# Gates prepared ahead, modulation chunks summed by 32x32 turns, an expert table begun with early tiles, weights gathered per block

**Profiler page.** How to read it: one execution, slowest core, us unless ns; L and a number is a source line. 1 busy time by engine, 2 the same in 40 slices (tenths; PEclk the granted TensorE clock), 3 DMA queues, 4 the chain that set the end, 5 groups by cost and what they waited for, 6 DMA issues and landing times. The chain is left out here.

```text
span 3975.5 us, 45903 instructions
## 1 busy us (share of the span) xinstructions
PE 3741.8 (94%) x18108; PEld 1997.1 (50%) x18108; DVE 1737.1 (44%) x2905; ACT 952.4 (24%) x1981; POOL 458.2 (12%) x348
## 2 busy tenths in 40 slices
PE   6999999999799699999977999999898999999999
PEld 3554444555455444444435457876655444444444
DVE  2479998655455100000012334555353343343246
ACT  2311111544122122222113312222243311111001
POOL 0032231311210211010111111211000000000000
PEclk8979999999899799999986999999899999999999
DMA  4213232121645489898956222222113111111434
GB/s 172 74 35 119 77 138 81 30 61 36 219 146 194 166 335 335 330 341 328 342 201 236 90 71 88 94 81 86 52 35 116 41 43 43 43 43 43 130 109 158
DMA packets 294008, 533.04 MB, mean 134 GB/s; under 512 B 24132, under 2 KB 103060, under 8 KB 291518
## 3 DMA queue, kind: packets, MB, share of 16 engines
q1 hardware_dynamic: 272574, 472.17, 34.3%
q0 software_dynamic: 11952, 43.52, 2.7%
q10 hardware_dynamic: 9296, 14.75, 1.0%
HBM read 462.67 MB, written 67.72 MB: 133 GB/s over the span
## 5 line engine op out<-in xcount | busy, mean ns | idle before, releaser
L561 PE MATMUL ch_side<-aT,space 128*128 128x512 f32 x896 | 391.9, 596 | 0.0
L1738 DVE TENSOR_SCALAR ex_y<-ex_y,ex_entry 128x1024 f32<-128x1024 f32 x32 | 41.1, 1284 | 639.7 <-PE ex_y L1658 639.7
L561 PEld LDWEIGHTS ch_side<-aT,space 128*128 128x128 f32 x896 | 168.9, 191 | 213.2 <-issue 210.5
L1642 PE MATMUL ex_a<-space,ex_xT 128*128 128x512 f32 x512 | 228.5, 600 | 6.2 <-ACT ex_xT L1709 6.2
L2962 PE MATMUL en_bank<-en_h,en_up 128*128 128x512 f32 x528 | 233.8, 593 | 0.0
L1658 PE MATMUL ex_y<-aT,ex_actT 128*128 128x512 f32 x512 | 227.9, 599 | 0.7 <-ACT ex_actT L1721 0.7
L1642 PE MATMUL ex_b<-space,ex_xT 128*128 128x512 f32 x512 | 225.0, 593 | 0.0
L2124 PE MATMUL mx_duo<-mx_chunks,mx_region 128*128 128x512 f32 x384 | 183.6, 635 | 0.0
L667 DVE MAX8 ch_best<-ch_score 128x8 f32<-128x384 f32 (+5 forms) x192 | 171.6, 894 | 6.1
L668 DVE MATCH_REPLACE8 ch_score<-ch_best,ch_score 128x384 f32<-128x384 f32 (+5 forms) x192 | 168.1, 875 | 0.0
L1642 PEld LDWEIGHTS ex_a<-space,ex_xT 128*128 128x128 f32 x512 | 98.5, 193 | 130.3 <-issue 130.3
(11 more groups left out here) (536 smaller groups left out, 5900.2 us busy)
## 6 DMA issues: line engine op xcount, KB each, us to landing
space<-exp_w SPq DMA_DIRECT2D x64, 2048.0 KB, 12.6
aT<-exp_w SPq DMA_DIRECT2D x32, 2048.0 KB, 13.9
en_up<-w_down SPq DMA_DIRECT2D x132, 256.0 KB, 3.6
space<-w_ada SPq DMA_DIRECT2D x12, 2048.0 KB, 8.3
mx_x<-proj_padded SPq DMA_DIRECT2D x96, 256.0 KB, 3.6
space<-ada_w SPq DMA_DIRECT2D x8, 2048.0 KB, 14.1
aT<-w_in SPq DMA_DIRECT2D x7, 2048.0 KB, 8.6
proj<-ch_out ACTq DMA_DIRECT2D x56, 256.0 KB, 2.0
```

The source lines that it names most:

```text
L561: last = nc.tensor.matmul(side_ps[i % 2][:, 0:width], hT[:, k, t * P:(t + 1) * P], by[:, k, 0:width], start=k == 0, stop=k == KD - 1)
L1642: last = nc.tensor.matmul(ps[:, :], xT[b][:, k, :], w13[b][s][:, k, :], start=k == 0, stop=k == KD - 1)
```

**Starting point.**

| | before |
|---|---|
| median of 3 runs | 3973.13 us (3967.18 to 3975.65) |
| profiled execution | 3977.49 us |
| span of its trace | 3975.5 us |
| TensorE matmul busy | 3741.8 us, 94% of the span |
| VectorE busy | 1737.1 us, 44% |
| ScalarE busy | 952.4 us, 24% |
| GpSimd busy | 458.2 us, 12% |
| mean granted TensorE clock | 0.947 of full |

**Computes.**

```python
c_act = silu(c)
mod = matmul(c_act, ada_w) + ada_b              # the second block has such a mod of its own
proj = matmul(h, w_in); (..., g_fox, g_dsa) = split(proj)
merged = (sigmoid(g_fox + b_gate[:D]) * matmul(out_fox, w_proj_fox)
        + sigmoid(g_dsa + b_gate[D:]) * matmul(out_dsa, w_proj_dsa))
x = x + gt1 * matmul(merged, w_out)
h2 = rmsnorm(x, norm2_g) * (1.0 + sc2) + sh2
# experts: 32 in 4 groups; the best group of a token, its best two experts
weights = (g_w[:, None] * top_p).reshape(-1)
order = argsort(expert); tok = order // 2; xs = h2[tok]
y = ragged_dot(silu(ragged_dot(xs, w1)) * ragged_dot(xs, w3), w2)
y = y * weights[order][:, None]
x = x + gt2 * segment_sum(y, tok)
```

**Patch.**

1. **Gates.** `choose` loads the gate bias, GpSimd adds it to each gate tile between ScalarE's copy and the store, and SyncE stores those tiles; the weighing of modulation chunks on GpSimd is woven between these additions. `attending` loads the gates of tiles 0 and 1 and the whole of `w_out`, whose second half it held back until the last unit was weighted and now asks for when the last unit is scored. `joining` adds no bias, and TensorE starts with three merges before the first turn.
2. **Modulation of the second block.** Each chunk, with one accumulator, is turned by 32x32 squares and reduced on VectorE; four matmuls at the end sum all chunks.
3. **Table.** VectorE, not GpSimd, writes `picks`; those of the first six tiles, and their blocks, are written and multiplied ahead of the last two tiles. Half of the last `hT` is written by VectorE.
4. **Weights.** The product that placed the weights in the table is gone. GpSimd stores them to memory, and `experts` gathers 128 of them per block.

```diff
@@ choose
+                if i in gates:
+                    sp.wait_ge(biased, gates.index(i) + 1)
+                    sp.dma_start(rows(g.d["proj1"])[:, t, c:c + CH], out[i % OUTS][:, :]).then_inc(stored[i % OUTS], 16)
...
+            def add_bias(i):
...
+                pool.wait_ge(side_copied, i + 1)
+                TT(out[i % OUTS][:, :], out[i % OUTS][:, :], gate_bias[:, c:c + CH], ALU.add).then_inc(biased, 1)
+            for i in range(NT, len(tasks)):
+                if i in gates:
+                    add_bias(i)
+                n, step = divmod(i - NT, 7)
+                if 1 <= step <= 4 and n < len(vectors):
+                    weigh(n, step - 1)
@@ attending
+            sp.dma_start(gate[0], gate_v[:, 0, :]).then_inc(g.first_gates[0], 16)
...
-            sp.dma_start(w_out[0], out_v[:, :, 0:CH]).then_inc(g.out_loaded[0], 16)
-            sp.wait_ge(weighted, U)
-            sp.dma_start(w_out[1], out_v[:, :, CH:D]).then_inc(g.out_loaded[1], 16)
+            sp.dma_start(w_out[0][0], out_v[:, 0:4, 0:CH]).then_inc(g.out_loaded[0], 16)
+            for a in range(2):
+                sp.wait_ge(scored[a], U)
+            sp.dma_start(gate[1], gate_v[:, 1, :]).then_inc(g.first_gates[1], 16)
+            sp.dma_start(w_out[0][1], out_v[:, 4:8, 0:CH]).then_inc(g.out_loaded[0], 16)
+            for half in range(2):
+                sp.dma_start(w_out[1][half], out_v[:, 4 * half:4 * half + 4, CH:D]).then_inc(g.out_loaded[1], 16)
@@ joining, TensorE
-                for n in turns[t + 2]:
-                    pe.wait_ge(weighed, KD * (n + 1))
-                    row_columns(nc, logit_bank(t)[:, 64 + 4 * n:68 + 4 * n], acc[n % ACCS], ones[:, 0:1])
...
-            for t in range(NT):
-                merge(t, 0)
+            merge(0, 0)
+            merge(0, 1)
+            merge(1, 0)
+            flip_m(0)
+            for t in range(1, NT):
                 if t >= 2:
+                    merge(t, 0)
                     flip_x(t - 2)
                 merge(t, 1)
...
             logit(NT - 2)
+            count(0, bank[0][:, 0:EARLY * NE], slice(0, EARLY)).then_inc(counted, 1)
             flip_x(NT - 1)
-            count(0, bank[0][:, 0:EARLY * NE], slice(0, EARLY)).then_inc(counted, 1)
             logit(NT - 1)
...
+            for q in range(P // Q):
+                last = nc.tensor.matmul(bank[4][q * Q:(q + 1) * Q, 0:CHUNKS * CH // P], same_row[:, :], some, start=True, stop=True)
+            for n, columns in enumerate((range(2 * EARLY), range(2 * EARLY, 2 * NT))):
+                pe.wait_ge(picked, columns.stop)
+                pe.wait_ge(placed, n + 1)
+                for i in columns:
+                    last = nc.tensor.matmul(bank[3][:, 0:TABLE], picks[:, i, :], in_block[:, i, :], start=i == 0, stop=i == 2 * NT - 1)
+            last.then_inc(told, 1)
...
-            pe.wait_ge(weighted, 1)
-            for i in range(2 * NT):
-                last = nc.tensor.matmul(bank[4][:, 0:TABLE], picks[0][:, i, :], in_block[1][:, i, :], start=i == 0, stop=i == 2 * NT - 1)
-            last.then_inc(valued, 1)
@@ joining, VectorE
+                    V.transpose(acc_turned[:, :], to).then_inc(folded, 1)
+                    dve.wait_ge(folded, 2 * n + 1)
+                    V.tensor_reduce(parts[:, n, :], acc_turned[:, :].rearrange("p (b i) -> p b i", i=Q), AX, ALU.add).then_inc(folded, 1)
...
                 mix(t, 0)
-                weigh("first", t)
+                if t >= 1:
+                    weigh("first", t)
                 mix(t, 1)
+                if t == 0:
+                    weigh("first", t)
...
+            def pick_rows(tiles):
+                for t in range(tiles.start, tiles.stop):
+                    for j in range(2):
+                        TS(picks[:, 2 * t + j, :], rows_iota[:, :], row_at[:, t, j:j + 1], code[:, t, j:j + 1], ALU.is_equal, ALU.mult).then_inc(picked, 1)
@@ joining, GpSimd
+            pool.wait_ge(weighted, 1)
+            pool.dma_start(g.d["moe_w"][0:SLOTS, :].rearrange("(t p j) n -> p t (j n)", p=P, j=2), g.weight[:, :, :]).then_inc(g.moe_w_stored, 16)
@@ experts
+                    pool.indirect_dma_start(weight[b][:, :], None, g.d["moe_w"], bass.IndirectOffsetOnAxis(entry[b][:, 1:2].bitcast(U32), 0)).then_inc(weight_loaded[b], 16)
...
-                    dve.wait_ge(copied_s, i * 2 + (b + 1))
-                    nc.vector.tensor_scalar(y[b][:, :], y_ps[:, :], entry[b][:, 2:3].bitcast(F32), None, ALU.mult).then_inc(y_ready, 1)
+                    dve.wait_ge(weight_loaded[b], i * 16 + 16)
+                    nc.vector.tensor_scalar(y[b][:, :], y_ps[:, :], weight[b][:, :], None, ALU.mult).then_inc(y_ready, 1)
```

More of the change, by code:

```diff
@@ L529, in choose @@
         weighed, turned, one_set = g.sem("ch_weighed"), g.sem("ch_turned"), g.sem("ch_one_set")
+        gate_bias = sb("gate_bias", [P, 2 * D])
+        bias_loaded, biased = g.sem("ch_bias_loaded"), g.sem("ch_biased")
         first = TOPK // P
@@ L533, in choose @@
         turn_behind = {NT + 7 * n + 6: n for n in range(len(vectors))}
+        gate_at = lambda kind, n: columns[n] - C_GATE if kind == "column" and columns[n] >= C_GATE else None
+        gates = [i for i, (kind, n, t) in enumerate(tasks) if gate_at(kind, n) is not None]
         flat = lambda t, w: t[:, :, :].rearrange("p a b -> p (a b)")[:, 0:w]
@@ L599, in side @@
                 nc.scalar.copy(out[i % OUTS][:, 0:width], side_ps[i % 2][:, 0:width]).then_inc(side_copied, 1)
-                act.wait_ge(side_copied, i + 1)
-                act.dma_start(rows(g.d["proj1"])[:, t, c:c + width], out[i % OUTS][:, 0:width]).then_inc(stored[i % OUTS], 16)
+                if i not in gates:
+                    act.wait_ge(side_copied, i + 1)
+                    act.dma_start(rows(g.d["proj1"])[:, t, c:c + width], out[i % OUTS][:, 0:width]).then_inc(stored[i % OUTS], 16)
             i = 0
@@ L621, in _, with weigh @@
         def _(pool):
+            TT = nc.gpsimd.tensor_tensor
             nc.gpsimd.memset(one[:, :], 1.0).then_inc(one_set, 1)
[L623 to L634, removed]
+            def weigh(n, step):
+                if step == 0:
+                    pool.wait_ge(g.vector_loaded, 16 * (n + 1))
+                    TT(w_vector, w_vector, g.cT[:, 0:KD].unsqueeze(2).broadcast_to([P, KD, CH]), ALU.mult).then_inc(weighed, 1)
+                    return
+                pool.wait_ge(weighed, 4 * n + step)
+                if step < 3:
+                    half = KD >> step
+                    TT(w_vector[:, 0:half, :], w_vector[:, 0:half, :], w_vector[:, half:2 * half, :], ALU.add).then_inc(weighed, 1)
+                else:
+                    if n >= 2:
+                        pool.wait_ge(turned, n - 1)
+                    TT(row[n % 2][:, :], w_vector[:, 0, :], w_vector[:, 1, :], ALU.add).then_inc(weighed, 1)
+            def add_bias(i):
+                _, n, _ = tasks[i]
+                c = columns[n] - C_GATE
+                if i == gates[0]:
+                    pool.wait_ge(bias_loaded, 16)
+                pool.wait_ge(side_copied, i + 1)
[6 more added lines that the diff above has]
+                    weigh(n, step - 1)
         @block.vector
@@ L762, in _ @@
             w_proj, w_out = joining_weights(space, dsa)
+            gate = joining_gates(space)
+            gate_v = rows(g.d["proj1"])[:, :, C_GATE:C_GATE + 2 * D]
             sp.wait_ge(reduced, 2 * DSA)
@@ L1041, in joining_weights, with joining_gates @@
     w_proj = dsa[:, 0:2 * W // P * D].rearrange("p (s k n) -> p s k n", s=2, n=D)
-    w_out = [space[:, a * D:(a + 4) * D].rearrange("p (k n) -> p k n", n=CH) for a in (12, 0)]
+    w_out = [[space[:, a * D:(a + 2) * D].rearrange("p (k n) -> p k n", n=CH) for a in halves] for halves in ((12, 4), (0, 2))]
     return w_proj, w_out
+def joining_gates(space):
+    return [space[:, a * D:(a + 2) * D] for a in (14, 6)]
 def attentions(nc, g, x_dram, space, dsa, aT):
@@ L1079, in joining @@
         proj_loaded, out_loaded = g.proj_loaded, g.out_loaded
-        gate_bias, gate1 = sb("gate_bias", [P, 2, D]), sb("gate1", [P, D])
-        gate = [space[:, (4 + 2 * b) * D:(6 + 2 * b) * D].rearrange("p (s n) -> p s n", n=D) for b in range(2)]
+        gate1 = sb("gate1", [P, D])
+        gate = [a.rearrange("p (s n) -> p s n", n=D) for a in joining_gates(space)]
         merged, mT = [sb(f"merged{b}", [P, D]) for b in range(2)], [sb(f"mT{b}", [P, KD, P]) for b in range(2)]
@@ L1095, in joining @@
         m1, m2 = sb("m1", [P, NT]), sb("m2", [P, NT])
-        p1, weight = sb("p1", [P, NT]), sb("weight", [P, NT, 2])
+        p1, weight = sb("p1", [P, NT]), g.weight
         ahead, nblk_i = sb("ahead", [P, NT + 1, NE]), sb("nblk_i", [P, NE], I32)
@@ L1101, in joining @@
         rows_iota, blocks_iota, place, empty = sb("rows_iota", [P, P]), sb("blocks_iota", [P, TABLE]), sb("place", [P, 1]), sb("empty", [P, 1])
```

(107 more changed lines are left out.)

48 lines of the change are left out of this document (19 added, 29 removed).

**Outcome.** New time over old: 0.9899, so faster.

| | before | after |
|---|---|---|
| median | 3970.15 us of 4 runs | 3928.04 us of 4 runs (3924.66 to 3930.38) |
| profiled execution, span | 3977.49 us, 3975.5 us | 3928.56 us, 3926.7 us |
| TensorE matmul busy | 3741.8 us | 3702.7 us |
| VectorE busy | 1737.1 us | 1739.0 us |
| GpSimd busy | 458.2 us | 472.1 us |

The ratio of the times is 0.9899 (95% interval 0.9884 to 0.9913): 42.1 us less. The time lies in the stated range, 6 us from the forecast; 3 of these 6 us come from the kernel before, whose median was 3973.13 us over the three runs behind the forecast and is 3970.15 us with a fourth.

The account below looks back on a forecast made before the run. The prediction took TensorE to bound the kernel where the change acts; minus 17, 11, 9 and 4 and plus 2 us summed to minus 39, from 3973 to 3934 us, with a range of 3915 to 3960 us.

Parts of the forecast that it names:

- The one-column matmuls: In joining, the 96 row-column matmuls, all about 11.4 us, leave TensorE and VectorE takes their work: minus 11 us.
- The wait before the first turn: At the start of joining, biased gates and three merges ahead remove nearly all of TensorE's 20.31 us wait: minus 17 us.
- The 3 us expected to be lost to the next chunk: In joining, VectorE loading and weighing the first modulation chunks one after the other gives back some 3 us.
- The table: Behind joining's last tile, VectorE's picks and only the last two tiles' quarter left end the table product earlier: minus 9 us.
- Between the table and the first expert turn: After the table product, two row gathers and the weights' store replace the weight product and its wait: minus 4 us.
- The later stores of the gates: In choose, the gates' stores get one more step, costing some 2 us at the end: plus 2 us.
- The way to a slower kernel: In the experts, 128 tiny reads per block delay each of 32 blocks by 1.7 us: 3988 us; slower had chance 0.05.

**Why the prediction was right: its sum held, two of its terms were off against each other.**

The kernel became 42.1 us faster because TensorE lost work and waits in `joining`, the stage between attention and experts: from its first record to the first expert turn the traces have 45.4 us less. The largest part, 22.9 us, is the removal of the 96 one-column matmuls that summed the modulation chunks, and half of that is TensorE's clock: with them put back alone the kernel took 3952.2 us instead of 3928.0, and with dense matmuls of about the same busy time in their place 3935.4 us.

- **The one-column matmuls, forecast at minus 11 us, measured at minus 22.9.** This term was mis-sized: it counted their records alone. With them put back, their records took 11.1 us and the stretch grew by 22.2 us. The trace of before already held the rest. Behind them the first logits took 3.61 us at a granted clock of 0.50, and each next projection 8.4 to 8.8 us; without them these take 1.87 and 7.11 us at 1.00. Contention for memory is no explanation, since the DMA engines were as busy beside the fast projection (1.01) as beside the slow one (0.90).
- **The wait before the first turn, forecast at minus 17 us, measured at minus 15.5.** The size was right and the reason half right. The prediction gave the gain to gates biased ahead and a turn behind three merges. With those two gates loaded and biased late in the changed kernel, only 2.1 us came back. The 20.31 us wait of before was ended by the first modulation chunk, weights of a side job: it landed at 1025.5 us, was weighed on VectorE until 1031.5 us between the two mixes of tile 0, and only then came the merged tile. Moving that chunk alone in the kernel before took 6.2 us from this stretch, not 15.5, since the first gate's load, GpSimd's bias and ScalarE's opening then set the turn. So neither part does it alone; what the third merge ahead of the turn adds was not run by itself, and how the rest divides stays open. The 3 us expected to be lost to the next chunk were seen, as a wait of 4.01 us. VectorE in the kernel before:

```profile
1025.49 0.49 DVE L1417 TENSOR_SCALAR jn_acc<-space,cT 128x512 f32<-128x512 f32 x1 [4.57 <-DMA space<-w_ada]
1026.01 5.48 DVE L1420 SCALAR_TENSOR_TENSOR jn_acc<-space,cT,jn_acc 128x512 f32<-128x512 f32 x7
...
1032.72 0.69 DVE L1393 TENSOR_TENSOR jn_merged<-space 128x512 f32<-128x512 f32 x1
```

- **The table, forecast at minus 9 us, measured at minus 9.8, by another course.** Only a quarter of the product was to be left at the end. In fact all 32 matmuls ran in one piece of 7.04 us, since the blocks of the first six tiles were ready only at 1266.5 us, and those of the last two before TensorE reached them. What went is the wait for GpSimd's one-hot rows. In the kernel before GpSimd wrote the last of them at 1318.3 us, 7.4 us behind the blocks, which VectorE had ready at 1311.0 us; from the last counting matmul to the product it was 13.4 us, and it is 3.5 us now. VectorE writes 12 rows in 3.15 us, where GpSimd took 0.8 us for one and 0.6 us for its twin, which only the weight product used but the table product waited for too; how the gain divides between the faster engine and the missing twins was not run. The ends of these waits, first before, then after:

```profile
1305.02 0.58 PE L1271 MATMUL jn_bank<-jn_ahead,jn_ones 128*128 128x32 f32 x2
1318.34 0.59 POOL L1367 TENSOR_SCALAR dsa<-jn_rows_iota,jn_row_at 128x128 f32<-128x128 f32 x1
...
1262.62 0.58 PE L1310 MATMUL jn_bank<-jn_ahead,jn_ones 128*128 128x32 f32 x2
1265.73 0.80 DVE L1503 TENSOR_TENSOR dsa<-jn_blocks_iota,jn_block_at 128x612 f32<-128x612 f32 x1
```

- **Between the table and the first expert turn, forecast at minus 4 us, measured at plus 2.9.** This step failed: it took two gathers and a store in place of the weight product to cost less than the product. The product and its wait went (11.9 us), but the stage does not end before GpSimd is through with its transfers (their landing and its own work on them were not told apart): the next stage's first VectorE record came 13.5 us behind the last one, where it was 1.5 us before, 7.8 us with the weights' stores on SyncE, and 2.7 us with the first row gathers moved behind the barrier too. In the kernel before the gathers were issued at 1326.8 and 1328.2 us, beside the weight product, which ended at 1338.0 us, and so were not seen.
- **The later stores of the gates, forecast at plus 2 us, measured at plus 1.5**: from the first score of the choosing to the first score of the attention it is 463.9 us before and 465.4 after; the other runs have 464.7 us with the gates as before and 466.0 to 466.9 us with them as changed or nearly so.
- **The way to a slower kernel, 128 small reads per block beside DMA engines that are 0.90 busy, did not come.** The same 1907 matmuls of the experts take 705.3 and 705.8 us. The reads land in 6.2 us (median), and a block takes some 22 us.

So errors of 12 us too little gain and 7 us too much stood against each other. That the sum, minus 39 us, came within 3 us of the measured minus 42.1 is in part luck.

**What to carry to other kernels.**

Price narrow matmuls among dense ones by the granted clock of the records behind them too, not by their own records alone; moving such a sum to an engine that idles can be worth twice its busy time. Before a wait is credited to one cause, follow the chain of the operand that it names to the last thing that arrived: here it was a side job's load, standing in VectorE's order between two halves of a tile. And when a step off the end of a stage goes, ask what it covered: transfers issued late by GpSimd had been hidden by it.

**What the runs showed of the hardware.**

- TensorE was fully busy by its records and still fell to half clock: with the one-column matmuls put back, 24 of them in 2.60 us were followed by logits at a granted clock of 0.59 and a projection at 0.76, while 6 records of dense matmuls in 2.57 us at the same place left both at 1.00. The 24 also load weights 24 times, the dense ones 6 times; which of the two, the single column or the weight loads, matters was not told apart. A value of 0.50 is the lower of the clock's two levels, 1.2 GHz, and 1.00 the upper, 2.4 GHz; the values between are stretches with both. In the kernel before with its first modulation chunk moved, the 24 left the logits at 1.00 and the projection behind them at 0.80. A group of 8 was followed by projections of 8.8 us in the kernel before, and of 7.11 us in that run and in the one with the matmuls put back; why stays open. The Trainium skill, TensorE: Matmul & The Clock Gate, What's actually happening, says that "the default state is throttled, and activity releases the throttle"; the rows agree, with 0.59 and 0.76 behind the one-column matmuls, and show that a TensorE without a gap in its records can lose its full clock.
- VectorE's addition of two tiles in SBUF, started at 1015.48 us, took 4.96 us instead of 0.69 us beside an addition of 4.49 us that GpSimd had started at 1015.40 us (the kernel before with its first modulation chunk moved). Its multiplications with one operand in PSUM took 0.68 to 0.69 us beside GpSimd (in the kernel before, at 1017.08 and 1017.68 us, beside a bias addition from 1015.87 to 1020.38 us). The Trainium skill, SBUF — State Buffer, Who interferes with whom, says that a VectorE instruction with two SBUF inputs contends with a GpSimd instruction that reads SBUF. The Trainium skill, SBUF — State Buffer, Summary: rules for kernel authors, says that the second one to issue is blocked until the first finishes. The rows agree: VectorE's addition ended at 1020.44 us, 0.55 us behind GpSimd's. Taking the bias out of the stage took such waits out with it: all 16 of these additions take 0.69 us after the change, and up to 4.74 us before.
